# Feed-forward layers with seven half-size products in place of eight, tokens as the stationary operand

**Trace summary.** How to read it: one execution, slowest core, us unless ns; L and a number is a source line. 1 busy time by engine, 2 the same in 40 slices (tenths; PEclk the granted TensorE clock), 3 DMA queues, 4 the chain that set the end, 5 groups by cost and what they waited for, 6 DMA issues and landing times.

```text
span 2837.7 us, 30084 instructions
## 1 busy us (share of the span) xinstructions
PE 2577.2 (91%) x12597; PEld 1809.0 (64%) x12597; DVE 611.5 (22%) x1308; ACT 445.9 (16%) x780; POOL 49.6 (2%) x63
## 2 busy tenths in 40 slices
PE   8999999999999999999999989998889998555656
PEld 7887788888888878888877553343334765212212
DVE  2011321013011231003134652121114153000001
ACT  1001310013001421003223431000002142000001
POOL 0000000000000002000000100000000000000000
PEclk9999999999999999999999999999999999878778
DMA  9447684465447468444422229999999227999998
GB/s 311 151 148 234 206 287 149 153 202 193 151 159 240 158 221 208 158 152 155 152 79 97 75 94 363 421 421 422 422 422 382 95 75 279 421 421 422 422 422 340
DMA packets 278243, 700.94 MB, mean 247 GB/s; under 512 B 16696, under 2 KB 200168, under 8 KB 230952
## 3 DMA queue, kind: packets, MB, share of 16 engines
q1 hardware_dynamic: 270944, 686.73, 65.4%
q10 hardware_dynamic: 5088, 8.33, 0.9%
q0 software_dynamic: 2112, 4.46, 0.9%
HBM read 695.30 MB, written 4.06 MB: 246 GB/s over the span
## 4 chain that ended last, share of the span: by engine, by line
PE 76%; DMA 19%; DVE 3%; issue 1%; SPq 1%; ACT 1%; ACTq 0%; POOL 0%; DVEq 0%
PE bank L556 74%; DMA ring<-moe_w 18%; PE bank L565 1%; SPq L3176 1%; ACT AR L2568 0%; DVE AR L1691 0%; DVE AR L2085 0%; DMA AR<-vec 0%; DMA cst<-const 0%; DVE AR L1700 0%; DVE AR L1688 0%; ACT L2568 0%; DVE H L1694 0%; DVE AR L1694 0%; DVE AR L2342 0%
## 5 line engine op out<-in xcount | busy, mean ns | idle before, releaser
L556 PE MATMUL bank<-H,ring 128*128 128x256 f32 (+1 forms) x5104 | 1132.3, 383 | 3.2 <-issue 1.5
L556 PEld LDWEIGHTS bank<-H,ring 128*128 128x128 f32 x5104 | 959.6, 189 | 161.5 <-issue 28.1
L556 PE MATMUL bank<-ring,AR 128*32 128x512 f32 (+1 forms) x2832 | 541.6, 692 | 199.1 <-DMA ring<-moe_w 191.4
L556 PEld LDWEIGHTS bank<-ring,AR 128*32 128x32 f32 (+1 forms) x2832 | 174.3, 138 | 546.9 <-issue 533.8
L556 PE MATMUL bank<-AR,ring 128*128 128x256 f32 (+3 forms) x1520 | 332.9, 379 | 0.0
L556 PEld LDWEIGHTS bank<-AR,ring 128*128 128x128 f32 (+3 forms) x1520 | 283.4, 187 | 42.2 <-issue 1.0
L556 PE MATMUL bank<-AR 128*128 128x128 f32 (+15 forms) x1176 | 284.8, 422 | 12.7 <-DVE AR L2429 6.2
L2568 ACT ACTIVATE AR<-bank 128x512 f32<-128x512 f32 (+4 forms) x182 | 106.2, 587 | 1174.0 <-PE bank L556 768.9
L1688 DVE TENSOR_TENSOR AR<-bank,AR 128x512 f32<-128x512 f32 (+2 forms) x114 | 78.6, 689 | 865.3 <-PE bank L556 825.3
L2568 ACT ACTIVATE AR<-AR 128x512 f32<-128x512 f32 (+5 forms) x162 | 98.8, 635 | 858.2 <-DVE AR L1688 784.2
L556 PEld LDWEIGHTS bank<-AR 128*128 128x128 f32 (+8 forms) x1176 | 158.7, 185 | 99.6 <-issue 77.3
(11 more groups left out here) (137 smaller groups left out, 686.4 us busy)
## 6 DMA issues: line engine op xcount, KB each, us to landing
ring<-moe_w SPq DMA_DIRECT2D x368, 1024.0 KB, 15.2
ring<-ffn_w SPq DMA_DIRECT2D x132, 1024.0 KB, 5.5
ring<-ada_w SPq DMA_DIRECT2D x48, 1024.0 KB, 5.3
ring<-m_w_in SPq DMA_DIRECT2D x26, 1024.0 KB, 10.1
ring<-even_w_in SPq DMA_DIRECT2D x24, 1024.0 KB, 5.0
AR<-moe_w SPq DMA_DIRECT2D x18, 512.0 KB, 7.3
ring<-m_w_out SPq DMA_DIRECT2D x8, 1024.0 KB, 11.8
ring<-ple_gate SPq DMA_DIRECT2D x8, 1024.0 KB, 4.9
```

Source lines behind the costliest of these rows:

```text
L556: ins = pe.matmul(o, lhsT, rhs, start=start, stop=stop, skip_group_check=True)
```

**Starting point.**

| | before |
|---|---|
| median of 3 runs | 2839.53 us (2837.23 to 2839.59) |
| span of the profiled execution | 2837.7 us, at a mean granted clock of 0.964 |
| own time of the profiled execution | not recorded beside its span |
| TensorE busy | 2577.2 us (91%) |
| VectorE busy | 611.5 us (22%) |
| ScalarE busy | 445.9 us (16%) |
| moved by DMA | 700.94 MB, 247 GB/s over the span |

**Computes.**

```python
def rmsnorm(x, g):
    y = xf * lax.rsqrt(jnp.mean(xf * xf, axis=-1, keepdims=True) + EPS)
    return (y * g.astype(jnp.float32)).astype(x.dtype)
...
def swiglu(h, w1, w3, w2):
    return (jax.nn.silu(h @ w1) * (h @ w3)) @ w2
...
def half_ffn(x, g, w1, w3, w2):
    return x + FFN_RES * swiglu(rmsnorm(x, g), w1, w3, w2)
...
    for layer in range(DEPTH):
        x = half_ffn(x, ffn_norm[layer, 0], ffn_w1[layer, 0], ffn_w3[layer, 0], ffn_w2[layer, 0])
        h = rmsnorm(x, mix_norm[layer])
...
        x = half_ffn(x, ffn_norm[layer, 1], ffn_w1[layer, 1], ffn_w3[layer, 1], ffn_w2[layer, 1])
        gate = jax.nn.sigmoid(rmsnorm(x, ple_norm[layer]) @ ple_gate[layer])
        x = x + gate * (p[layer] @ ple_proj[layer])
```

**Change tried.** Each feed-forward matrix product is cut in two along tokens, inputs and outputs, and computed by Strassen's scheme in Winograd's form: seven half-size products of sums of quadrants in place of eight. VectorE makes the sums of the weight quadrants (t1 to t4, d1 to d4), of the tokens and of the hidden features, and adds the products up from PSUM; ScalarE copies some products out of PSUM. Now the tokens, 128 of them, are the stationary operand and the weights stream 512 wide (384 in the last third). The results therefore have tokens on the partitions, and TensorE transposes the hidden features before the second product and the output before it is added to the residual. The inverse root is a column of two values (RC), applied in the silu and the product behind it. The queue loads quarters of w1 and w3, four slots to a group g, of which there are six, and pairs of half-chunks of w2 in six steps j. The loops of the layers are unrolled. The retention's decay tables move to other addresses, and GpSimd starts its part of the second block after the fourth feed-forward layer in place of ahead of it.

```diff
+        FH = FF // 2
+        PAIRS = ((0, 512), (512, 512), (1024, 384))
+        QUAD = {"11": 0, "22": 1, "12": 2, "21": 3}
...
+                def up(name, b, g, left, right, start):
+                    n = PAIRS[g // 2][1]
+                    fill(f"{pre}{name}{g}", b)
+                    for k in range(4):
+                        if name == "xa" and g == 0:
+                            pe.wait_ge(h_ready, first + k + 1)
+                        mm(bank[b][:, 0:n], left(k), right[:, k * n:(k + 1) * n], start and k == 0, k == 3,
+                           full[b] if k == 3 else None)
+                def tokens_of(i, j):
+                    return lambda k: H[:, 4 * j + k, i * P:(i + 1) * P]
+                def sums_of(n):
+                    return lambda k: XS[:, n, k, :]
+                def p1(g):
+                    loaded[f, "up", g] = [(s, 16 * n + 16) for s, n in (loads.next() for _ in range(4))]
+                    arrive(loaded[f, "up", g][0])
+                    up("xa", X[g % 2], g, tokens_of(0, 0), quarter(f, g, 0), True)
+                def p2(g):
+                    arrive(loaded[f, "up", g][1])
+                    pe.wait_ge(h_ready, first + 8)
+                    up("y", Y[g % 2], g, tokens_of(0, 1), quarter(f, g, 1), True)
+                def p6(g):
+                    pe.wait_ge(sig("sums"), 28 * f + 2)
+                    pe.wait_ge(sig("t2"), 12 * f + g + 1)
+                    up("xb", X[g % 2], g, sums_of(1), TB, False)
+                def p7(g):
+                    pe.wait_ge(sig("sums"), 28 * f + 3)
+                    pe.wait_ge(sig("t3"), 12 * f + g + 1)
+                    up("z7", Z[g % 2], g, sums_of(2), quarter(f, g, 2), True)
+                def p5(g):
+                    pe.wait_ge(sig("t1"), 12 * f + g + 1)
+                    up("xc", X[g % 2], g, sums_of(0), TA, False)
+                def p3(g):
+                    arrive(loaded[f, "up", g][3])
+                    pe.wait_ge(sig("sums"), 28 * f + 4)
+                    up("xd", X[g % 2], g, sums_of(3), quarter(f, g, 3), False)
+                def p4(g):
+                    pe.wait_ge(sig("t4"), 12 * f + g + 1)
+                    up("z4", Z[g % 2], g, tokens_of(1, 1), quarter(f, g, 1), False)
+                    held.extend(s for s, _ in loaded[f, "up", g])
+                def turn_quadrant(q, g, b):
+                    if q == "12":
+                        emptied(pe, f"{pre}xd{g}")
+                    else:
+                        pe.wait_ge(sig("hid"), 3 * (3 * f + g // 2) + ("11", "22", "21").index(q) + 1)
+                    fill(f"{pre}t{q}{g}", b)
+                    count = PAIRS[g // 2][1] // P
+                    for j in range(count):
+                        turn(bank[b][:, j * P:(j + 1) * P], SG[:, QUAD[q], j * P:(j + 1) * P],
+                             full[b] if j == count - 1 else None)
...
+                for g in range(6):
+                    p1(g)
+                    if g > 0:
+                        p3(g - 1)
+                    if g == 1 and f == 3:
+                        ctx_turns(1)
+                    p2(g)
+                    if g > 0 and g % 2 == 0:
+                        turn_quadrant("22", g - 1, TT[1])
+                    if g > 0:
+                        p4(g - 1)
+                    p6(g)
+                    if g > 0 and g % 2 == 0:
+                        turn_quadrant("12", g - 1, TT[0])
+                    p7(g)
+                    if g > 0 and g % 2 == 0:
+                        turn_quadrant("21", g - 1, TT[1])
+                    if g % 2:
+                        turn_quadrant("11", g, TT[0])
+                    p5(g)
...
+                place = {1: X[0], 2: Y[0], 6: Z[0], 7: Y[1], 5: X[1], 3: Z[1], 4: TT[1]}
+                def down(n, js):
+                    b = place[n]
+                    if js[0] == 0:
+                        fill(f"{pre}d{n}", b, counted=n == 1)
+                    for j in js:
+                        if n == 1:
...
+                        count = 1 if j == 5 else 2
+                        a, h = down_half(f, j, 0), down_half(f, j, 1)
+                        for k in range(count):
+                            at = slice((2 * j + k) * P, (2 * j + k + 1) * P)
+                            left = {1: HT[:, 0, at], 2: HT[:, 2, at], 4: HT[:, 1, at], 7: HT[:, 3, at]}.get(n)
+                            if left is None:
+                                left = hidden_sums(j)[:, {5: 0, 6: 1, 3: 2}[n], k * P:(k + 1) * P]
+                            right = {1: a[:, k, 0], 2: h[:, k, 0], 3: h[:, k, 1], 4: h[:, k, 0], 7: a[:, k, 1]}.get(n)
+                            if right is None:
+                                right = (TA if n == 5 else TB)[:, D * (j % 2) + 512 * k:D * (j % 2) + 512 * (k + 1)]
...
+                            mm(bank[b][:, :], left, right, j == 0 and k == 0, j == 5 and end, signal)
+                        if n == 4 and j < 4:
+                            held.extend(s for s, _ in loaded[f, "down", j])
+                down(1, (0,))
+                p3(5)
+                down(2, (0,))
+                turn_quadrant("22", 5, TT[0])
+                p4(5)
+                turn_quadrant("12", 5, TT[0])
+                down(6, (0,))
+                down(7, (0,))
+                down(5, (0,))
+                turn_quadrant("21", 5, TT[0])
+                down(3, (0,))
+                down(4, (0,))
+                for j in range(1, 4):
+                    for n in (1, 2, 6, 7, 5, 3, 4):
+                        down(n, (j,))
+                def turn_output(q, b):
+                    pe.wait_ge(sig("c_out"), 4 * f + ("11", "21", "22", "12").index(q) + 1)
+                    fill(f"{pre}x{q}", b, counted=False)
+                    for k in range(4):
+                        turn(bank[b][:, k * P:(k + 1) * P], SG[:, QUAD[q], k * P:(k + 1) * P], full[b] if k == 3 else None)
+                down(1, (4, 5))
+                down(2, (4, 5))
+                down(6, (4, 5))
+                down(7, (4, 5))
+                turn_output("11", TT[0])
+                down(4, (4, 5))
+                down(5, (4, 5))
+                turn_output("21", place[1])
+                down(3, (4, 5))
+                for j in (4, 5):
+                    held.extend(s for s, _ in loaded[f, "down", j])
+                turn_output("22", 1)
+                turn_output("12", 2)
...
+                def t1(g):
+                    parts = loaded[f, "up", g]
+                    arrive(parts[0])
+                    arrive(parts[2])
+                    if g:
+                        filled(dve, f"{pre}xc{g - 1}")
+                    n = 4 * PAIRS[g // 2][1]
+                    tt(TA[:, 0:n], quarter(f, g, 2), quarter(f, g, 0), ALU.subtract).then_inc(sig("t1"), 1)
+                def t3(g):
+                    arrive(loaded[f, "up", g][3])
+                    dve.wait_ge(sig("t1"), base + g + 1)
+                    tt(quarter(f, g, 2), quarter(f, g, 3), quarter(f, g, 2), ALU.subtract).then_inc(sig("t3"), 1)
+                def t2(g):
+                    arrive(loaded[f, "up", g][3])
+                    dve.wait_ge(sig("t1"), base + g + 1)
+                    if g:
+                        filled(dve, f"{pre}xb{g - 1}")
+                    n = 4 * PAIRS[g // 2][1]
+                    tt(TB[:, 0:n], quarter(f, g, 3), TA[:, 0:n], ALU.subtract).then_inc(sig("t2"), 1)
+                def t4(g):
+                    arrive(loaded[f, "up", g][1])
+                    filled(dve, f"{pre}y{g}")
+                    dve.wait_ge(sig("t2"), base + g + 1)
+                    n = 4 * PAIRS[g // 2][1]
+                    tt(quarter(f, g, 1), quarter(f, g, 1), TB[:, 0:n], ALU.subtract).then_inc(sig("t4"), 1)
+                def add(name, part, copied, g):
+                    n = PAIRS[g // 2][1]
+                    emptied(dve, f"{pre}{copied}{g}")
+                    b = filled(dve, f"{pre}{name}{g}")
+                    tt(PART[:, part, 0:n], PART[:, part, 0:n], bank[b][:, 0:n], ALU.add).then_inc(free[b], 1)
...
+                first = [H[:, 4 * j:4 * j + 4, i * P:(i + 1) * P] for i in range(2) for j in range(2)]
+                dve.wait_ge(h_ready, H_AT[f"ffn{f}"])
+                tt(XS[:, 0], first[2], first[3], ALU.add).then_inc(sig("sums"), 1)
+                dve.wait_ge(sig("sums"), 28 * f + 1)
+                tt(XS[:, 1], XS[:, 0], first[0], ALU.subtract).then_inc(sig("sums"), 1)
+                t1(0)
+                t2(0)
+                t3(0)
+                tt(XS[:, 2], first[0], first[2], ALU.subtract).then_inc(sig("sums"), 1)
+                tt(XS[:, 3], first[1], XS[:, 1], ALU.subtract).then_inc(sig("sums"), 1)
...
+                for g in range(6):
+                    if g:
+                        t1(g)
+                        second(g - 1)
+                        t3(g)
+                        t2(g)
+                        if g % 2 == 0:
```

(197 more changed lines are left out.)

230 lines of the change are left out of this document (146 added, 84 removed).

**Outcome.** Run time went down by 2.8%.

The changed kernel takes 2760.36 us (2757.72 to 2762.46, 4 runs) against 2839.56 us (2837.23 to 2844.03, 4 runs) for the kernel before beside it: ratio 0.9723, 95% interval 0.9709 to 0.9737, 79.2 us less.

The account below looks back on a forecast made before the run. The prediction took TensorE itself to bound the feed-forward layers. 113 us less for products, minus 26 for transposes and 18 for waits, gave 69 us less: 2770 us, with 2752 to 2796 us as the range.

Parts of the forecast that it names:

- The seven products: Feed-forward layers: one product in eight removed at the same cost per column, 28.3 us less a layer, 113 us in four.
- The transposes: Feed-forward layers: 44 hidden and 16 output transposes a layer on TensorE, 0.109 us each, 6.5 us a layer, 26 in all.
- VectorE's sums hidden in the steady part: Inside the layers: sums take 13 us against 24 of matmuls (up), 6.5 against 12 (down), so TensorE should not wait.
- The way to a slower kernel: Sums late in every group, 2 us exposed at 12 groups in 4 layers: 96 us, about 2849 us; slower 0.03.
- The waits: Starts and ends of the feed-forward layers, with some waits for four-part loads: 4.5 us a layer, 18 us in all.
- At the start of a layer: Token and weight sums of 6.0 us stand against two products of 3.4 us: 1 to 2 us of TensorE wait.
- The ends: End of each layer: an addition, four transposes and the addition to x replace one addition, 1.5 to 3 us more.
- What lies behind: The expert layers behind, where transfers bound, start earlier by as much as is gained and keep their length.

Follow-up runs that it names:

- few transposes: The changed kernel with one 128x128 transpose per quadrant in place of four or three: 2746.0 us; with the position table also loaded early, 2739.31 us.
- early table: The changed kernel with GpSimd's eight slow position-table loads issued after the second mixer, not after the fourth feed-forward layer: 2755.74 us.

**Why the prediction was right, and where it was off.**

The main cause of the 79.2 us is that TensorE streams one column in eight less through the feed-forward layers, at a nearly unchanged cost per column. With an eighth product put back, and nothing else undone, the kernel took 2865.5 us against 2760.4, which is 27 us more than the kernel before at 2839: without the dropped product the rest of the change is a loss. The mechanism is the one that was forecast. The sum was 113 us for the products, less 26 for transposes, less 18 for waits, 69 us; the trace gives 118 us, 26 and about 10 of added waits, 82 us against the 81 measured over the layers, and then 4 are lost behind them. The 10 us between the 2770 forecast and the 2760 measured are these: 5 more from the products, 8 less of waits, and a loss of 4 behind the layers that had been put at nothing and hides part of the other two.

- **The seven products, forecast at 113 us less: right in kind, 5 us too small.** The forecast divided 60 us by 280 records, 0.2143 us for 256 columns. From one start to the next it is 0.2159 us before, and 0.429 us for 512 columns after, 0.6% less for each column. With 1056 records a layer before and 378 of 512 and 112 of 384 columns (0.3225 us) after, that is 29.6 us a layer, 118 us, of which the width of 512 makes 4 to 5. The repeated product cost 105.5 us by the end of the four layers, and 7.3 us of waits vanished with it, which makes the 113 expected of it. So neither the wide streaming nor the swap of the stationary operand carries the gain: the old stream already ran back to back, 60.00 of 60 us.
- **The transposes, forecast at 26 us more.** Right, at 0.109 us each. Taking 44 of the 60 of a layer away, with the wait for the position table (which GpSimd loads for the second block) out of the way, took 4.4 us off each of the first two layers and 17.7 us off the span (in which one half clock gone and one new, 1.7 us each, cancel); that is 0.109 us each less 0.33 us a layer that come back as a longer wait at its end.
- **VectorE's sums hidden in the steady part.** Right. With the sums cut to 128 elements VectorE was busy 245 us less and the span fell by 4.7 us, most of it waits at the starts of layers. In the changed kernel it idles 9.87 us in a group before it may write its buffer again. The way to a slower kernel that the prediction named, 2 us exposed per group, did not show.
- **The waits, 4.5 us a layer and 18 us in all: this is the term that was mis-sized.** At the start of a layer TensorE waited for the first sum of weights, 2.1, 1.2 and 2.4 us in the first three and nothing in the fourth, where 1.7 us of other products stand ahead; in the third came 1.7 us of half clock. The ends cost 0.34 us each by their rows and not 1.5 to 3 us: three of the four output quadrants are turned under or behind the last products, so only a rest of one 0.69 us addition is bare, and behind three of the layers stand products that do not need the result. Two waits of 0.98 and 1.57 us for ScalarE, ahead of the turns of the per-layer inputs and of the context, were not foreseen. All this is about 11 us. The kernel before had start waits of its own, 1.43 us for constants and about 1.1 us of gaps ahead of scaled inputs, which are gone or smaller, so the waits added are about 9 us, and 10 with the next one.
- **A wait that belongs to the moved loads.** 0.83 us more, behind the fourth layer, is not a layer's end at all: one scaled input took VectorE 1.96 us in place of 0.35 while GpSimd started its loads beside it. With the eight small loads issued earlier the input took 0.35 us and the wait was gone, 1.1 us in all.
- **What lies behind, forecast to keep its length: off by 4.1 us.** The space of the weight sums pushed GpSimd's slow loads behind the fourth layer. TensorE then waited 1.04 us for them, and half clock behind the wait cost another 3.3 us. With the eight small loads issued early the wait went, the clock stayed at 1.00, and the kernel took 2755.7 us. The waits for expert weights were 191 us before and after, as foreseen.

Open: 1 to 2 us of the difference between the two spans are not assigned to a row. Half clock behind the same gap comes in some executions and not in others, so parts of 1.7 us are read from single traces and do not separate in the medians.

**What to carry to other kernels.**

On a TensorE that is busy back to back in fp32, an algorithm with fewer products is paid by the columns it drops, at the measured cost per column, as long as the additions go to an engine that idles and each sum has a product or two ahead of it. Take transposes by the step between them and not by the length of their rows, and look for the exposed sums at the start of a stage, where nothing stands ahead. Take the price of a record, too, from one start to the next: a count over a window takes in the records that its edges cut. When a buffer is put where an unrelated later stage loads its tables, follow that load: here it gave back 4 of the 81 us gained and 1 us inside them, and issuing the part that does not need the space early brought them back.

**What the runs showed of the hardware.**

A short idle time of TensorE can cost more than itself. After the gap of 2.20 us in the third layer the granted clock was 0.67 for the stretch from 617.90 us, between the two levels of 1.2 and 2.4 GHz on the mean, and eight records took 5.21 us to the next product in place of the 3.51 behind the gap of 1.07 us:

```profile
617.90:621.40 3.50, 3.50 (x6) 1.59 (x7) 3.50 (x4) 0.00 (x0) 0.00 (x0) 0.67 0.06 23
```

It is not a matter of the gap's length alone. The same gap of 2.20 us, with few transposes, left the clock at 1.00:

```profile
608.90:612.50 3.60, 3.56 (x9) 1.68 (x10) 3.60 (x4) 0.00 (x0) 0.00 (x0) 1.00 0.05 22
```

A gap of 1.04 us ahead of the position table's products was followed by a clock of 0.61 over 6.1 us, while one of 1.42 us (few transposes, first layer) was followed by full clock, and one of 1.99 us in the first layer with the early table by 0.67. The gap of 1.57 us in the fourth layer stands in every trace of the changed kernel and its variants: in three of them (kernel after, early table, eighth product) full clock followed, and in three (few transposes with either table, short sums) a clock of 0.54 or 0.55. Each such stretch of half clock cost 1.6 to 3.9 us. The Trainium skill ("TensorE: Matmul & The Clock Gate", HAM oscillation) describes this gate and what waits inside a loop of products cost by it; here single waits of one to two microseconds were enough, in some executions.

VectorE can be slowed by GpSimd. A scaled input of 256 elements takes VectorE 0.35 us on the mean of 48. The one that ran while GpSimd issued the first of its small strided loads took 1.96 us, in each of the three traces where the two met; the longest in the four other traces is 0.36 us:

```profile
1210.73 4.36 POOL L3531 DMA_DIRECT2D AR<-na_rpb  x2 [0.29 <-POOL AR L3528]
1211.06 1.96 DVE L1855 TENSOR_SCALAR H<-XC,col 128x256 f32<-128x256 f32 x1
```

What in GpSimd's work holds VectorE up was not tested.
